# Output products by tile of tokens, and the feed-forward's norm and first products inside the mixers' block

**Profiler page.** One profiled execution on the slowest core, in us unless ns is written; L12 is line 12 of the kernel. 1 busy time (PEld: TensorE's weight loads), 2 busy tenths in 40 slices (PEclk: granted clock), 3 DMA queues, 4 the chain that ended last, 5 costly groups with the idle time before them and its releaser, 6 DMA issues. The chain is left out here.

```text
span 2019.5 us, 31668 instructions
## 1 busy us (share of the span) xinstructions
PE 1839.5 (91%) x12866; PEld 1568.5 (78%) x12866; DVE 1605.6 (80%) x2111; ACT 1091.0 (54%) x1316; POOL 145.0 (7%) x151
## 2 busy tenths in 40 slices
PE   2989989999989989999999968998899999999998
PEld 2867769997876769997877657876788888788887
DVE  6778888977787888987579487646788888887987
ACT  3643536653653637562564433124577677776775
POOL 0000000000000000000056047300000000000000
PEclk9989999999999999999999988988899999999999
DMA  7567766565567756656522100006599899899998
GB/s 293 206 227 242 248 235 254 213 226 211 198 215 257 257 198 261 234 194 232 187 74 63 61 12 15 19 15 234 181 361 375 314 376 377 321 374 340 337 373 310
DMA packets 158288, 460.54 MB, mean 228 GB/s; under 512 B 11072, under 2 KB 13760, under 8 KB 155584
## 3 DMA queue, kind: packets, MB, share of 16 engines
q1 hardware_dynamic: 158144, 458.52, 62.7%
HBM read 457.43 MB, written 1.05 MB: 227 GB/s over the span
## 5 line engine op out<-in xcount | busy, mean ns | idle before, releaser
L217 DVE TENSOR_TENSOR me_wlow<-me_w,me_whigh 128x2048 fp32r<-128x2048 f32 (+1 forms) x201 | 446.6, 2246 | 77.8 <-ACT me_whigh L212 72.0
L212 ACT ACTIVATE me_whigh<-me_w 128x2048 fp32r<-128x2048 f32 (+1 forms) x203 | 380.1, 1885 | 115.9 <-PE ps L225 106.5
L225 PE MATMUL ps<-me_whigh,me_xlow 128*128 128x512 f32 x528 | 206.6, 391 | 0.0
L223 PE MATMUL ps<-me_whigh,me_xhigh 128*128 128x512 f32 x512 | 203.1, 397 | 3.5 <-PEq L4097 2.0
L223 PE MATMUL ps<-up_xhigh,ffn_whigh 128*128 128x256 f32 x704 | 200.2, 284 | 2.2 <-issue 1.1
L224 PE MATMUL ps<-me_wlow,me_xhigh 128*128 128x512 f32 x512 | 200.1, 391 | 0.0
L225 PE MATMUL ps<-up_xhigh,ffn_wlow 128*128 128x256 f32 x704 | 199.6, 284 | 0.0
L224 PE MATMUL ps<-up_xlow,ffn_whigh 128*128 128x256 f32 x704 | 199.6, 283 | 0.0
L217 DVE TENSOR_TENSOR ffn_wlow<-ffn_w,ffn_whigh 128x2048 fp32r<-128x2048 f32 (+1 forms) x72 | 149.3, 2110 | 43.1 <-ACT ffn_whigh L212 42.9
L217 DVE TENSOR_TENSOR mix_wlow<-mix_w,mix_whigh 128x1024 fp32r<-128x1024 f32 (+2 forms) x116 | 140.0, 1210 | 23.0 <-ACT mix_whigh L212 22.9
L212 ACT ACTIVATE ffn_whigh<-ffn_w 128x2048 fp32r<-128x2048 f32 (+1 forms) x72 | 123.2, 1760 | 43.1 <-PE ps L225 43.1
(11 more groups left out here) (682 smaller groups left out, 4165.8 us busy)
## 6 DMA issues: line engine op xcount, KB each, us to landing
me_w<-w_exp_gate SPq DMA_DIRECT2D x34, 2048.0 KB, 9.6
me_w<-w_exp_up SPq DMA_DIRECT2D x34, 2048.0 KB, 10.0
me_w<-w_exp_down SPq DMA_DIRECT2D x32, 2048.0 KB, 10.1
mix_w<-w_mix SPq DMA_DIRECT2D x108, 512.0 KB, 4.0
mix_ada_w<-ada_w SPq DMA_DIRECT2D x96, 512.0 KB, 4.6
ffn_w<-ffn_w_up SPq DMA_DIRECT2D x20, 2048.0 KB, 7.7
ffn_w<-ffn_w_down SPq DMA_DIRECT2D x8, 2048.0 KB, 8.8
sec_w<-w_in SPq DMA_DIRECT2D x31, 512.0 KB, 3.7
```

Of the source, the lines that this page charges most:

```text
L212: return nc.scalar.activation(high, x, ACT.Copy)
L217: return nc.vector.tensor_tensor(low, x, high.bitcast(F32), ALU.subtract)
L223: nc.tensor.matmul(out, lh, rh, start=start, stop=False)
L225: return nc.tensor.matmul(out, ll, rh, start=False, stop=stop)
```

**Timings so far.**

| what | us |
|---|---|
| median of three runs (lowest, highest) | 2018.31 (2018.05, 2020.98) |
| the profiled execution, span from its first to its last instruction | 2019.5 |
| PE busy | 1839.5 (91%) |
| DVE busy | 1605.6 (80%) |
| ACT busy | 1091.0 (54%) |
| mean granted TensorE clock | 0.965 |
| last output product of the mixer to first product of the feed-forward, layer 0 | 283.83 to 299.18 |
| the same, layer 1 | 745.2 to 761.11 |

**Task.**

```python
def _mixer(h, positions, w_in, q_norm_w, kv_norm_w, w_uq, w_ukv, conv_w, conv_b,
           gate_b, head_norm_w, w_br_mla, w_br_mlstm, w_out):
    bsz, s_len, _ = h.shape
    split_at = [int(s) for s in np.cumsum(IN_SIZES)[:-1]]
    proj = h @ w_in
    c_q, c_kv, k_rope, q_m, k_m, v_m, o_m, i_m, f_m, g_mla, g_mlstm = jnp.split(proj, split_at, axis=-1)

    q = (_rmsnorm(c_q, q_norm_w) @ w_uq).reshape(bsz, s_len, MLA_HEADS, QK_NOPE + QK_ROPE)
    q_nope, q_rope = q[..., :QK_NOPE], _rope(q[..., QK_NOPE:], positions)
    kv = (_rmsnorm(c_kv, kv_norm_w) @ w_ukv).reshape(bsz, s_len, MLA_HEADS, QK_NOPE + V_HEAD)
    k_nope, v = kv[..., :QK_NOPE], kv[..., QK_NOPE:]
    k_rope = _rope(k_rope, positions)
    y_mla = _mla_attention(q_nope, q_rope, k_nope, k_rope, v).reshape(bsz, s_len, MLA_W)

    qk = jax.nn.silu(_causal_dwconv(jnp.concatenate([q_m, k_m], axis=-1), conv_w, conv_b))
    q_m, k_m = jnp.split(qk, 2, axis=-1)
    i_pre, f_pre = jnp.split(jnp.concatenate([i_m, f_m], axis=-1) + gate_b, 2, axis=-1)
    hd = (bsz, s_len, MLSTM_HEADS, MLSTM_HEAD_DIM)
    hm = _mlstm_chunkwise(q_m.reshape(hd), k_m.reshape(hd) * (MLSTM_HEAD_DIM ** -0.5),
                          v_m.reshape(hd), i_pre.astype(jnp.float32),
                          jax.nn.log_sigmoid(f_pre.astype(jnp.float32)))
    hm = _rmsnorm(hm, head_norm_w.reshape(MLSTM_HEADS, MLSTM_HEAD_DIM))
    y_mlstm = jax.nn.sigmoid(o_m) * hm.reshape(bsz, s_len, MLSTM_W)

    merged = (jax.nn.sigmoid(g_mla) * (y_mla @ w_br_mla)
              + jax.nn.sigmoid(g_mlstm) * (y_mlstm @ w_br_mlstm))
    return merged @ w_out

def _conv_ffn(h, w_up, conv_w, conv_b, w_down):
    u = _causal_dwconv(h @ w_up, conv_w, conv_b)
    a, val = jnp.split(u, 2, axis=-1)
    return (jax.nn.gelu(a) * val) @ w_down

def first_block(x, c, positions, ada_w, ada_b, norm_mix_w, w_in, q_norm_w, kv_norm_w,
              w_uq, w_ukv, mlstm_conv_w, mlstm_conv_b, mlstm_gate_b, mlstm_head_norm_w,
              w_br_mla, w_br_mlstm, w_out, norm_ffn_w, ffn_w_up, ffn_conv_w, ffn_conv_b,
              ffn_w_down, final_norm_w):
    c_act = jax.nn.silu(c)
    for l in range(DEPTH):
        mod = (c_act @ ada_w[l] + ada_b[l])[:, None, :]
        sh1, sc1, g1, sh2, sc2, g2 = jnp.split(mod, 6, axis=-1)
        h = _rmsnorm(x, norm_mix_w[l]) * (1 + sc1) + sh1
        x = x + g1 * _mixer(h, positions, w_in[l], q_norm_w[l], kv_norm_w[l], w_uq[l], w_ukv[l],
                            mlstm_conv_w[l], mlstm_conv_b[l], mlstm_gate_b[l],
                            mlstm_head_norm_w[l], w_br_mla[l], w_br_mlstm[l], w_out[l])
        h = _rmsnorm(x, norm_ffn_w[l]) * (1 + sc2) + sh2
        x = x + g2 * _conv_ffn(h, ffn_w_up[l], ffn_conv_w[l], ffn_conv_b[l], ffn_w_down[l])
    return _rmsnorm(x, final_norm_w)
```

**Change tried.** Buffers: the ring of the mixer's weight pieces, the split x and three rooms for short-lived tensors are now allocated once (`Shared`) and used by both blocks; the feed-forward's two chunk buffers lie over the rooms and over the ring. In the mixer, the output pieces with kq 0 and 1 come first as before; the last four (c 0 and 1, kq 2 and 3) are all multiplied for tile 0 of tokens and then for tile 1. The residual goes by tile as well, and a new norm (`norm_behind`) squares half rows on ScalarE as they get ready and turns tile 0 apart from tile 1. The first chunk of the feed-forward's weights is fetched in quarters in the mixer's block and split there during the output products, the second is fetched there when the ring is free and split there behind the norm, and the fetch of the third begins there. The first four units (`UP_AHEAD`) are multiplied in the mixer's block, contraction tile by contraction tile, into four banks. The modulation's items have other planned times. In the feed-forward, TensorE begins with unit 4, and the spreading of g2 goes behind the first chunk of its down products. The core of the diff:

```diff
+class Shared:
+    def __init__(self, core, mem):
+        self.ring, self.rooms, self.first, self.spares = [], [], [], []
+        for which, name in enumerate(("", "high", "low")):
+            dt = F32R if which else F32
+            at = core.next_offset()
+            self.ring.append(core.sb(mem, f"ring_w{name}", [P, 4, SLICE], dt))
+            self.spares.append(core.sb_at(f"ring_end{name}", [P, 4 * SLICE - SLOT], F32, at + 4 * SLOT))
+        for which, name in enumerate(("", "high", "low")):
+            at = core.next_offset()
+            self.rooms.append(core.sb(mem, f"room_{which}", [P, SLOT]))
+            self.first.append(core.sb_at(f"chunk_w{name}", [P, KD, SLOT // KD], F32R if which else F32, at))
+        self.xs = [core.sb(mem, f"x{n}", [P, KD, SEQ], F32R) for n in ("high", "low")]
+    def chunk(self, which, slot):
+        if slot:
+            a = self.ring[which][:, :, :].rearrange("p s n -> p (s n)")[:, 0:SLOT]
+            return a.rearrange("p (k n) -> p k n", k=KD)
+        return self.first[which][:, :, :]
+    def spare(self, which):
+        return self.spares[which][:, :]
...
+def norm_behind(core, sem, what, x, ident, gain, shift, space, hT, xs, banks, ready, added, at, behind):
+    nc = core.nc
+    sums, halves, rstd, diag = space
+    squared, halved, rooted, diag_ready = (sem(f"{what}_{n}") for n in ("squared", "halved", "rooted", "diag"))
+    own, turned, fixed_v, fixed_s = (sem(f"{what}_{n}") for n in ("own", "turned", "fixed_v", "fixed_s"))
+    x_high, x_low = sem(f"{what}_high"), sem(f"{what}_low")
+    half = DM // 2
+    by_dve, by_act = (0, 1, 4, 5), (2, 3, 6, 7)
+    dve_order = (("fix", 0), ("fix", 1), ("low", 0), ("low", 1), ("fix", 4), ("low", 2), ("fix", 5), ("low", 3),
+                 ("low", 4), ("low", 5), ("low", 6), ("low", 7))
+    act_order = (("fix", 2), ("high", 0), ("fix", 3), ("high", 1), ("high", 2), ("high", 3), ("fix", 6), ("high", 4),
+                 ("fix", 7), ("high", 5), ("high", 6), ("high", 7))
+    def turned_part(i):
+        return core.ps[:, banks[i // 2], (i % 2) * SEQ:(i % 2 + 1) * SEQ]
+    def on_act(act):
+        for t in range(TT):
+            for c in range(2):
+                yield at["square"][2 * t + c]
+                act.wait_ge(added, 2 * t + c + 1)
+                nc.scalar.activation(hT[:, 4 * t + 2 * c:4 * t + 2 * c + 2, :].rearrange("p k n -> p (k n)"),
+                                     x[:, t, c * half:(c + 1) * half], ACT.Square, accum_out=sums[:, t, c:c + 1])\
+                    .then_inc(squared, 1)
+            yield at["root"][t]
+            act.wait_ge(halved, t + 1)
+            act.wait_ge(squared, 2 * t + 2)
+            nc.scalar.activation(rstd[:, t:t + 1], sums[:, t, 1:2], ACT.Sqrt, bias=halves[:, t:t + 1], scale=1.0 / DM)\
+                .then_inc(rooted, 1)
+        for n, (step, i) in enumerate(act_order):
+            yield at["fix"] + 0.7 * n
+            if n == 0:
+                act.wait_ge(ready, 1)
+                behind(act)
+            if step == "fix":
+                act.wait_ge(turned, i // 2 + 1)
+                nc.scalar.activation(hT[:, i, :], turned_part(i), ACT.Identity, bias=shift[:, i:i + 1],
+                                     scale=gain[:, i:i + 1]).then_inc(fixed_s, 1)
+            else:
+                if i in by_dve:
+                    act.wait_ge(fixed_v, by_dve.index(i) + 1)
+                else:
+                    act.wait_ge(fixed_s, by_act.index(i) + 1)
+                split_high(nc, xs[0][:, i, :], hT[:, i, :]).then_inc(x_high, 1)
+    def on_dve(dve):
+        for t in range(TT):
+            yield at["half"][t]
+            dve.wait_ge(squared, 2 * t + 1)
+            nc.vector.tensor_scalar(halves[:, t:t + 1], sums[:, t, 0:1], 1.0 / DM, EPS, ALU.mult, ALU.add)\
+                .then_inc(halved, 1)
+            yield at["inverse"][t]
+            dve.wait_ge(rooted, t + 1)
+            nc.vector.reciprocal(rstd[:, t:t + 1], rstd[:, t:t + 1]).then_inc(own, 1)
+            dve.wait_ge(own, t + 1)
+            nc.vector.tensor_scalar(diag[:, t, :], ident, rstd[:, t:t + 1], None, ALU.mult).then_inc(diag_ready, 1)
+        for n, (step, i) in enumerate(dve_order):
+            yield at["fix"] + 0.7 * n
+            if n == 0:
+                dve.wait_ge(ready, 1)
+            if step == "fix":
+                dve.wait_ge(turned, i // 2 + 1)
+                nc.vector.tensor_scalar(hT[:, i, :], turned_part(i), gain[:, i:i + 1], shift[:, i:i + 1], ALU.mult, ALU.add)\
+                    .then_inc(fixed_v, 1)
+            else:
+                dve.wait_ge(x_high, i + 1)
+                split_low(nc, xs[1][:, i, :], hT[:, i, :], xs[0][:, i, :]).then_inc(x_low, 1)
+    def on_pe(pe):
+        yield at["turn"][0]
+        pe.wait_ge(diag_ready, 1)
+        for i in range(KD):
+            nc.tensor.matmul(turned_part(i)[:, 0:P], x[:, 0, i * P:(i + 1) * P], diag[:, 0, :], start=True, stop=True)
+        yield at["turn"][1]
+        core.fill(turned_part(0)[:, P:2 * P], 20, P)
+        pe.wait_ge(diag_ready, 2)
+        for i in range(KD):
+            mm = nc.tensor.matmul(turned_part(i)[:, P:2 * P], x[:, 1, i * P:(i + 1) * P], diag[:, 1, :],
+                                  start=True, stop=True)
+            if i % 2:
+                mm.then_inc(turned, 1)
+    return on_pe, on_dve, on_act, x_low
...
         order += [("branch", 4 * b + 2 * j + i, 3.3) for b, j in branch_order for i in range(2)]
-        order += [("out", 4 * c + kq, 3.3) for kq in range(4) for c in range(2)]
+        order += [("out", 4 * c + kq, 3.3) for kq in range(2) for c in range(2)]
+        order += [("out", 4 * c + kq, 3.3) for c in range(2) for kq in range(2, 4)]
...
-        ada_spans = ((pieces.when("v", 0), pieces.when("br", 11), 0, CURRENT),
-                     (pieces.when("br", 15), pieces.when("branch", 2), CURRENT, 36),
-                     (pieces.when("branch", 7), pieces.clock - 2.0, 36, ada.n))
+        ada_spans = ((pieces.when("v", 0), pieces.when("br", 12), 0, 36),
+                     (pieces.when("br", 14), pieces.when("branch", 3), 36, 43),
+                     (pieces.when("branch", 7), pieces.clock - 12.0, 43, ada.n))
...
+                if p in tail:
+                    break
...
-                        mm = tokens(f"out{c}{t}", mT, w, 2, 2 * kq, 512, t, kq == 0, kq == 3, out_units)
+                        mm = tokens(f"out{c}{t}", mT, w, 2, 2 * kq, 512, t, kq == 0, False, out_units)
                 mm.then_inc(done, 1)
+            for t in range(TT):
+                for j, p in enumerate(tail):
+                    yield t_o + 6.6 * t + 1.65 * j
+                    c, kq = divmod(pieces.rows[p][1], 4)
+                    pieces.arrived(pe, p)
+                    pe.wait_ge(merge_low, kq + 1)
+                    mm = tokens(f"out{c}{t}", mT, pieces.halves(p), 2, 2 * kq, 512, t, False, kq == 3, out_units)
+                    if t:
+                        mm.then_inc(done, 1)
+                    elif kq == 3:
+                        mm.then_inc(first_out, 1)
+        tail = range(len(pieces.rows) - 4, len(pieces.rows))
+        t_o, t_e = pieces.at[tail[0]], pieces.clock
+        first_out = sem("first_out")
...
         def root_ahead_act(act):
-            yield pieces.clock
+            yield t_o - 9.0
             nc.scalar.activation(lat_rs[:, 0, 0:1], k["ones"][:, 0:1], ACT.Sqrt).then_inc(table_ahead, 1)
         def residual_dve(dve):
-            for c in range(2):
-                for t in range(TT):
-                    yield last("out", 4 * c + 3) + 1.5 * t
-                    dve.wait_ge(done, pieces.count("out", 4 * c + 3))
+            for t in range(TT):
+                for c in range(2):
+                    yield t_o + 6.6 * t + 3.3 * (c + 1) + 0.2
+                    if t:
+                        dve.wait_ge(done, pieces.count("out", 4 * c + 3))
+                    else:
+                        dve.wait_ge(first_out, c + 1)
                     dve.wait_ge(g_copied, 2)
                     dve.wait_ge(merged, 4)
                     if c:
-                        dve.wait_ge(residual_own, t + 1)
-                    out_units.close(nc.vector.tensor_tensor(tmp[:, t, :], out_units.bank(f"out{c}{t}"), g_row[:, c * 512:(c + 1) * 512],
-                                                        ALU.mult), f"out{c}{t}")
-                    yield last("out", 4 * c + 3) + 1.5 * t + 0.7
+                        dve.wait_ge(residual_own, 2 * t + 1)
+                    out_units.close(nc.vector.tensor_tensor(tmp[:, t, :], out_units.bank(f"out{c}{t}"),
+                                                            g_row[:, c * 512:(c + 1) * 512], ALU.mult), f"out{c}{t}")
                     out_units.read(dve, f"out{c}{t}")
                     dst = x[:, t, c * 512:(c + 1) * 512]
                     nc.vector.tensor_tensor(dst, dst, tmp[:, t, :], ALU.add).then_inc(residual_own, 1)
+        up_ready = sem("up_ready")
```

(157 more changed lines are left out.)

134 lines of the change are left out of this document (55 added, 79 removed).

**Effect.** Slower: a run takes 0.93% more time than it did.

| | before | after |
|---|---|---|
| median of four runs, us | 2018.47 | 2037.01 |
| lowest and highest, us | 2018.05, 2020.98 | 2032.69, 2040.85 |
| ratio, with its 95% interval | | 1.0093 (1.0070 to 1.0116) |
| profiled execution: its own time; span, us | not given; 2019.5 | 2032.69; 2030.8 |
| DVE busy in it, us | 1605.6 | 1600.9 |

The kernel became slower by 18.5 us, where 17 us less had been forecast. The profiled execution after is the fastest of the four, and its span is 11.3 us longer than that of before. At the first residual step of layer 1's feed-forward it is 18.0 us behind (949.97 instead of 931.93 us); from there to the end, which is nearly all the second part of the model that the change doesn't touch, it took 6.7 us less (1080.8 instead of 1087.6). So the two layers lost 18.0 us in these traces, near the 18.5 us of the medians.

A forecast was written before the change was run, and what follows sets the result against it. TensorE, nearly always busy elsewhere, idles at the change from mixer to feed-forward. Saving 12.5 us per layer, less 1.1 (g2), 2 (stalls) and 0.9 (clock), nets about 8.5, 17 in two layers: 2001 us, range 1992 to 2012.

The forecast's parts named there:

- The gain at the change of blocks: From the last output product to the feed-forward's fourth unit and block's end: 18.7 us instead of 31.2, 12.5 saved per layer.
- The spreading of g2: Now among the feed-forward's down products, it was to cost 1.1 us of TensorE per layer, given back from the saving.
- the stalls of TensorE: VectorE gets quarter splits, tile 0's residual and earlier modulation items; TensorE's resulting stalls were put at 2 us per layer.
- a lower clock in the first units: In the feed-forward's first units, a lower clock was to give back 0.9 us per layer.
- The way to slower: VectorE's 7.5 us new and 9 us moved work land whole on TensorE: about 2028 us; slower by over 0.2% had 0.06.

**Why the prediction was wrong.**

**Main cause of the measured outcome: the modulation items' new planned times.** With these three lines alone in the kernel before it took 2048.6 us, 31.0 us more; with all of the change but these lines it took 2020.7 us instead of 2037.0. They place more of VectorE's work (1.22 us an item) ahead of the two points where the heads' outputs are turned and split. At the first, in both layers, TensorE idles 7.0 us (0.8 before), at the second 6.3 us (2.7 before), and after the first it runs at half clock for some microseconds. A part of the loss, 6 to 8 us and hardly clear of the scatter, is one wait: the second set of items needs a row of its own, which is fetched only after item 31, takes 5.4 us, and whose Silu blocks ScalarE's queue; with the row fetched early the kernel took 2029.2 us, and the wait at the first turn was 2.9 us. Most of the rest is the amount of work between the two turns: 11 items instead of 6 made that stretch 39.1 us instead of 33.4. With a gap put in front of the second set the wait at the first turn was back at 0.8 us, but 13 items stood ahead of the second, the wait there grew to 9.9 us, and the time was 2031.4 us.

**The gain at the change of blocks: right.** Forecast were 6.3 us from the last output product to the first unit, 11.4 us for four units and 1 us for the block's end, 18.7 us in all; in layer 0 it took 5.98, 12.44 and 0.41, which is 18.8 us up to the first matmul of the fifth unit, instead of the 31.2 worked out for before. So 12.4 us are won there, where the sum had 12.5. That it fits so closely is in part luck: the units took 1 us more and the block's end 0.6 us less than forecast.

**The spreading of g2: mis-sized.** The sum had 1.1 us; the timeline after shows it among the down products:

```profile
445.28 1.95 PE L2197 MATMUL ps<-cv,ones 128*128 128x128 f32 x16
446.98 0.47 PE L232 MATMUL ps<-chunk_whigh,hid_high 128*128 128x512 f32 x1
```

16 matmul records for the 8 of the program; from their start to that of the next product 1.70 us go by. With it the rest of the feed-forward takes 157.1 us instead of 155.0. The turning of tile 0 (16 records) takes another 1.70 us of TensorE inside the output products (296.94 to 298.64), which the sum didn't have.

**The step that failed: "I put the stalls of TensorE at 2 us".** The prediction saw VectorE busy 20.65 of 21.9 us and 21.44 of 25 us, and still charged new and moved work at 2 us of stalls per layer, with 0.9 us for a lower clock in the first units. Measured, the mixer of layer 0 lost 16.5 us before the end of its last output product (5.2 up to the first turn, 5.7 up to the second, 5.6 from there), and that of layer 1 23.4 us. In layer 0 three waits of TensorE for VectorE's low parts took 16.4 us (7.0, 6.3 and 3.1) instead of 3.5, and behind the first the granted clock was 0.50 for 3.1 us. The way to slower that it named (the work lands whole on TensorE, 2028 us) had the mechanism right for VectorE; slower had a chance of 6 in 100. Its error was to count an engine's free time as an average. The heads' chain goes from TensorE to ScalarE to VectorE and back, and an item in one queue delays all three. It also looked only at VectorE: that a planned time also places a row's fetch and its Silu in ScalarE's queue was in the diff and was not traced.

**Why the old planned times don't give the gain either.** With the modulation's old planned times and all else of the change the kernel took 2020.7 us. The 12 late items then share the output products with the four quarter splits and tile 0's residual: VectorE is busy 14.0 of 14.0 us, TensorE waits 4.0 us for low parts and then has a mean clock of 0.75 for 11.2 us, and the stretch takes 56.9 us instead of 45.3. With those 12 items cut to 8 columns (their sums left out) the kernel took 2004.9 us; the same cut in the kernel before gave 2016.2 us, no difference. So the change of blocks is worth 11.8 us once VectorE has room. Of the 25.6 us of two changes of blocks (2 x 12.8, to the end of the fourth unit), 2 x 2.1 us in the feed-forwards and 2 x 2.8 us in the output products (48.1 instead of 45.3) are given back, which leaves 15.8. The traces of the two layers have 14.1 us (917.8 instead of 931.9 us up to the first residual step of layer 1's feed-forward), the medians 11.8; single executions of one kernel lie up to 9 us apart (the kernel before: 2012.2 to 2021.0 in 14 runs), so the 4 us between sum and medians are not explained further.

**What stays open.** From its norm to y0 (the attention heads' output, turned), layer 1 lost 10.9 us (182.9 instead of 172.0) and layer 0 only the 5.2, with 6.2 us more of wait in each. What is left in layer 1, 4.7 us, is about the scatter of single traces: in the five traces in which the items up to the first turn had their old times, y0 came at 202.6 to 205.9 us in layer 0 and 195.0 to 199.2 us after layer 0's residual step in layer 1. It shows in the granted clock of the attention's stretches: in four stretches of 20 us at the same distance from the norm it was 0.91, 0.83, 0.91 and 0.91 after, and 1.00, 0.91, 0.91 and 1.00 before, with TensorE's waits nearly the same. What sets it off wasn't tested. The waits at the two turns also don't make up the whole 31 us that the new times cost alone: they are 9.8 us longer per layer in that trace (7.3 and 6.0 us), about 20 us in two; the clock behind them (0.66 in the 6.3 us after the first) takes a part of the rest, which was not traced further.

**What to carry to other kernels.**

When work is pulled forward across a stage, ask what stands behind it in every in-order queue that it passes, not how busy the engine is on average. Here VectorE was busy 21.44 of 25 us in the branch products, and yet with five more items (6.1 us) in front of a chain of three engines that stretch became 5.7 us longer. Change the schedule of the filler work and the structure in separate kernels; here the structure was worth 11.8 us with room on VectorE, and the new times of the filler cost 31 us alone. A transfer that is released by the last use of a shared buffer must not be waited for, a few microseconds later, at the head of a queue that the critical chain needs.

**What the runs showed of the hardware.**

- A stall can cost more than its length. In 7.4 us with 0.41 us of matmuls the granted clock was 0.63, and in the 3.1 us behind 0.50; after 7 us in which TensorE was busy for 3.61, the mean was 0.75 for 11.2 us, which by itself is 2.8 us of full speed (an estimate: a quarter of 11.2). Not each stall does it: behind 10 us with TensorE busy for 7.28 it was 1.00 for the 9.4 us to the end of the output products.
- A broadcast of one row of 4 KB to 128 partitions took 5.3 to 5.4 us to land in each of four times after the change, and 5.3 to 6.3 us before it, while the mixer's 512 KB pieces of weights had medians of 4.2 and 4.0 us.
- A plain fp32 matmul of 128 columns, outside the split products, shows as two records and takes 0.21 us (1.70 us for 8, from start to start, twice); one of the three fp32r matmuls of a split product takes 0.118 us with 256 columns, from start to start.
